# Accumulations of 1092 columns in pieces of 512, 512 and 68 instead of three of 364, in a two-layer streaming trunk

### What is the reference?

```python
def conv_ffn(h, buf, w_up, conv_w, conv_b, w_down):
    u, new_buf = causal_dwconv(h @ w_up, buf, conv_w, conv_b)      # 1024 -> 6144
    g, val = jnp.split(u, 2, axis=-1)
    return (jax.nn.gelu(g) * val) @ w_down, new_buf                # 3072 -> 1024

def trunk(x, ...):
    for layer in range(DEPTH):                                     # 2
        hn = rmsnorm(x, norm_mix[layer])
        y = lru_mixer(hn, ...) if layer == 0 else rwkv7_mixer(hn, ...)
        x = x + y
        hn = rmsnorm(x, norm_ffn[layer])
        x = x + conv_ffn(hn, ...)
    return rmsnorm(x, norm_final), states
```

### Which lines change?

Each product of 1092 columns is made in pieces of 512, 512 and 68 columns. The accumulator is a contiguous stretch of 1092 columns over three PSUM banks, where before it was three stretches of 364 columns, each at the start of a bank. The instructions that read accumulators address them as one flat row. The last down product of each feed-forward block, which is made in two passes, keeps pieces of 364 columns. The 68 columns of the sums of squares move to another place in their bank. The number of matmuls stays as it was.

```diff
--- before.py
+++ after.py
@@ -35,6 +35,7 @@
 HIST = SAMPLE - 1
 CH = 3
 CW = COLS // CH
+PIECES = [slice(0, 512), slice(512, 1024), slice(1024, COLS)]
 PAD = 4
 ROW = PAD + COLS
 CHUNK = 64
...
@@ -251,13 +252,15 @@
         assert o <= c_at, (o, c_at)
 
         PS = ctx.enter_context(nc.psum_tensor("PS", [P, 8, 512], F32))
-        ACC = [PS[:, 0:3, 0:CW], PS[:, 3:6, 0:CW]]
+        FLAT = PS[:, :, :].rearrange("p b c -> p (b c)")
+        ACC = [FLAT[:, 0:COLS], FLAT[:, 1536:1536 + COLS]]
+        PART = [PS[:, 0:3, 0:CW], PS[:, 3:6, 0:CW]]
         PAIR = PS[:, 3:5, :].rearrange("p b c -> p (b c)")
 
         def sum_parts(m):
 
             spare = 3 * (m % 2) + 2
-            return [(PS[:, spare, CW:CW + COLS - 1024], 1024, COLS), (PS[:, 6, :], 0, 512), (PS[:, 7, :], 512, 1024)]
+            return [(PS[:, spare, 256:256 + COLS - 1024], 1024, COLS), (PS[:, 6, :], 0, 512), (PS[:, 7, :], 512, 1024)]
 
         names = """raw_in dma_w0 dma_w1 dma_vec dma_const dma_x0 dma_x1 dma_x2 dma_x3 dma_x4 dma_x5 dma_x6 dma_x7 dma_gw0 dma_gw1 dma_fp0 dma_fp1 dma_fs0 dma_fs1
             dma_spill0 dma_spill1 dma_spill2 dma_lr0 dma_lr1 dma_lr2 dma_lr3 dma_lr4 dma_in0 dma_in1 dma_in2 dma_pq0 dma_pq1 dma_pq2 dma_pair dma_sin dma_const2 dma_state
...
@@ -308,9 +311,6 @@
 
         def row2(t):
             return t.rearrange("p (j c) -> p j c", j=2)
-
-        def row3(t):
-            return t.rearrange("p (j c) -> p j c", j=CH)
 
         def tails(t, keep):
...
@@ -582,8 +582,8 @@
 
                 if f:
                     act.wait_ge(*t.at("post", 6 * f))
-                evacuate(m, row3(LR), ACT.Sigmoid, bias=vec("ga_b", f))
-                evacuate(m + 1, row3(LI), ACT.Sigmoid, bias=vec("gx_b", f))
+                evacuate(m, LR, ACT.Sigmoid, bias=vec("ga_b", f))
+                evacuate(m + 1, LI, ACT.Sigmoid, bias=vec("gx_b", f))
 
             def decay(f):
...
@@ -1302,8 +1302,8 @@
                     if before:
                         before()
                     for q, (a, b) in enumerate(((wh, xh), (wh, xl), (wl, xh))):
-                        for j in range(CH):
-                            mm = pe.matmul(acc[:, j, :], a, b[:, j * CW:(j + 1) * CW],
+                        for cols in PIECES:
+                            mm = pe.matmul(acc[:, cols], a, b[:, cols],
                                            start=(i == 0 and q == 0), stop=(i == len(blocks) - 1 and q == 2))
                     if after:
                         mm.then_inc(*t.made(after))
...
@@ -1354,8 +1354,8 @@
                 for q in range(2):
                     if m + q >= 2:
                         pe.wait_ge(*t.at(f"taken{(m + q) % 2}", (m + q) // 2))
-                    for j in range(CH):
-                        mm = pe.matmul(ACC[(m + q) % 2][:, j, :], GW[f % 2][:, q, :], U[f % 2][:, j * CW:(j + 1) * CW],
+                    for cols in PIECES:
+                        mm = pe.matmul(ACC[(m + q) % 2][:, cols], GW[f % 2][:, q, :], U[f % 2][:, cols],
                                        start=True, stop=True)
                     mm.then_inc(*t.made("acc_ready"))
...
@@ -1393,7 +1393,7 @@
                             c, r = 2 * (d % 4) + k, 2 * ((STEPS - 1) % 2) + k
                             for q, (wt, p) in enumerate(((WH[w], PH), (WH[w], PL), (WL[w], PH))):
                                 for j in range(a, z):
-                                    mm = pe.matmul(ACC[m % 2][:, j, :], wt[:, c, :], p[:, r, j * CW:(j + 1) * CW],
+                                    mm = pe.matmul(PART[m % 2][:, j, :], wt[:, c, :], p[:, r, j * CW:(j + 1) * CW],
                                                    start=(k == 0 and q == 0), stop=(k == 1 and q == 2))
                         mm.then_inc(*t.made("acc_ready"))
                         m += 1
...
@@ -1438,8 +1438,8 @@
                                                    (WH[s][:, k, :], HSL, 2), (sh, HSL, 1))):
                         if q == 0 and i == 4:
                             pe.wait_ge(*t.next("h_lo1"))
-                        for j in range(CH):
-                            mm = pe.matmul(acc[:, j, :], w, x[:, k, j * CW + c:(j + 1) * CW + c],
+                        for cols in PIECES:
+                            mm = pe.matmul(acc[:, cols], w, x[:, k, cols.start + c:cols.stop + c],
                                            start=(k == 0 and i == 0), stop=(k == KT - 1 and i == 5))
                     if k == KT - 1:
                         mm.then_inc(*t.made("acc_ready"))
...
@@ -1455,11 +1455,11 @@
                 for q in range(2):
                     pe.wait_ge(*t.at(f"taken{(m + q) % 2}", (m + q) // 2))
                 for i, (w, r) in enumerate(((WH[s], 0), (WH[s], 1), (WL[s], 0))):
-                    for j in range(CH):
+                    for cols in PIECES:
                         for q in range(2):
-                            mm = pe.matmul(ACC[(m + q) % 2][:, j, :], w[HALF[q], f, :], TR[HALF[q], r, j * CW:(j + 1) * CW],
+                            mm = pe.matmul(ACC[(m + q) % 2][:, cols], w[HALF[q], f, :], TR[HALF[q], r, cols],
                                            start=(i == 0), stop=(i == 2))
-                            if i == 2 and j == CH - 1:
+                            if i == 2 and cols is PIECES[-1]:
                                 mm.then_inc(*t.made("acc_ready"))
                 m += 2
             n += 1
...
@@ -1813,7 +1813,7 @@
             def take(m, d, bias=None):
 
                 dve.wait_ge(*t.at("acc_ready", m + 1))
-                x = row3(X[:, d, :])
+                x = X[:, d, :]
                 if bias is None:
                     tt(x, ACC[m % 2], x, ALU.add, f"taken{m % 2}", m // 2 + 1)
                 else:
...
@@ -1870,7 +1870,7 @@
             def scaled(out, m):
 
                 dve.wait_ge(*t.at("acc_ready", m + 1))
-                tt(row3(out), ACC[m % 2], row3(RL), ALU.mult, f"taken{m % 2}", m // 2 + 1)
+                tt(out, ACC[m % 2], RL, ALU.mult, f"taken{m % 2}", m // 2 + 1)
 
             def lru_conv(f):
                 copy(UB[:, PAD - 3:PAD], DV[:, 9:12, f], "hist")
...
@@ -1976,13 +1976,13 @@
 
                 for d in range(KT):
                     dve.wait_ge(*t.at("acc_ready", m + 1))
-                    tt(row2(X[:, d, WIDE]), ACC[m % 2][:, 0:2, :], row2(X[:, d, WIDE]), ALU.add, f"taken{m % 2}", m // 2 + 1)
+                    tt(row2(X[:, d, WIDE]), PART[m % 2][:, 0:2, :], row2(X[:, d, WIDE]), ALU.add, f"taken{m % 2}", m // 2 + 1)
                     m += 1
                     if d >= 2:
                         wide_added(d - 1)
                 for d in range(KT):
                     dve.wait_ge(*t.at("acc_ready", m + 1))
-                    tt(X[:, d, LAST], ACC[m % 2][:, 2, :], X[:, d, LAST], ALU.add, f"taken{m % 2}", m // 2 + 1)
+                    tt(X[:, d, LAST], PART[m % 2][:, 2, :], X[:, d, LAST], ALU.add, f"taken{m % 2}", m // 2 + 1)
                     m += 1
                     if d == 0:
                         wide_added(KT - 1)
...
@@ -2013,7 +2013,7 @@
                             if s == 0 and j == 0 and q == 0:
                                 dve.wait_ge(*t.next("rstd"))
                             dve.wait_ge(*t.at("acc_ready", m + 1))
-                            tt(row3(ub[:, PAD:ROW]), ACC[m % 2], row3(RS), ALU.mult, f"taken{m % 2}", m // 2 + 1)
+                            tt(ub[:, PAD:ROW], ACC[m % 2], RS, ALU.mult, f"taken{m % 2}", m // 2 + 1)
                             copy(ub[:, PAD + HIST - 1:PAD + SAMPLE], v[:, 4:6], "hist")
                             copy(FS[b][:, 2 * j + q, :, :], tails(ub[:, PAD:], 2), "kept")
                             conv(ub, out, [v[:, c:c + 1] for c in range(3)], v[:, 3:4],
```

More of the change, by code:

```diff
@@ L611, in _ @@
                 if k == 3:
-                    evacuate(m, row3(T[:, 0, PAD:ROW]), ACT.Copy)
+                    evacuate(m, T[:, 0, PAD:ROW], ACT.Copy)
                 if k >= 5:
@@ L618, in _ @@
             run(DV[:, 13, 0:1], CO[:, 0:1], ACT.Ln, "primed")
-            evacuate(m + 1, row3(LS[0]), ACT.Copy)
+            evacuate(m + 1, LS[0], ACT.Copy)
             w_hi(3, m + 2)
@@ L779, in _ @@
             half_acc = lambda h: ACC[m % 2][HALF[h]]
-            run(row3(lora)[HALF[0]], half_acc(0), ACT.Tanh, "lora")
-            run(row3(lora)[HALF[1]], half_acc(1), ACT.Copy, f"taken{m % 2}", n=m // 2 + 1)
+            run(lora[HALF[0]], half_acc(0), ACT.Tanh, "lora")
+            run(lora[HALF[1]], half_acc(1), ACT.Copy, f"taken{m % 2}", n=m // 2 + 1)
             mix_hi(m + 1, KT - 1)
-            evacuate(m + 1, row3(lora_g), ACT.Sigmoid)
+            evacuate(m + 1, lora_g, ACT.Sigmoid)
             run(TR[:, 0, 0:COLS], lora, ACT.Copy, "lora_hi")
@@ L798, in spill @@
                     act.wait_ge(*t.at(f"dma_spill{b}", (spills - 2) // 3))
-                evacuate(m, row3(row), func, bias=bias)
+                evacuate(m, row, func, bias=bias)
                 if t.latest:
@@ L815, in _ @@
```

(4 more changed lines are left out.)

### What does the profiler show before the change?

The page is one execution under the profiler, slowest core; times in us unless marked ns, Lnnn a source line. Parts: engine busy times, 40 slices in busy tenths (PEclk is TensorE's granted clock), DMA queues, the critical chain, the costliest instruction groups (busy, mean ns, idle before and its releaser), DMA issues.

```text
span 3144.1 us, 66739 instructions
## 1 busy us (share of the span) xinstructions
PE 3010.5 (96%) x29234; PEld 2891.6 (92%) x29234; DVE 1805.6 (57%) x1884; ACT 1023.8 (33%) x1281; POOL 965.1 (31%) x549
## 2 busy tenths in 40 slices
PE   8999999999999997889998999998999999999998
PEld 7899999999999997889997777887999999999997
DVE  7766765555656557512206777773566555565657
ACT  6533411111111113633326667764311111111113
POOL 1322223222222223313314555552132322222221
PEclk9999999999999999999998999999999999999999
DMA  3111111111111111242232222213111111111111
GB/s 107 46 44 41 39 44 41 48 48 41 48 41 48 41 48 34 81 174 86 90 110 73 70 69 71 75 48 102 41 48 41 41 48 48 41 48 41 48 41 71
DMA packets 88684, 185.66 MB, mean 59 GB/s; under 512 B 29024, under 2 KB 53088, under 8 KB 88416
## 3 DMA queue, kind: packets, MB, share of 16 engines
q1 hardware_dynamic: 81504, 154.73, 15.6%
q10 hardware_dynamic: 6912, 26.84, 2.1%
HBM read 145.01 MB, written 36.53 MB: 58 GB/s over the span
## 4 chain that ended last, share of the span: by engine, by line
PE 78%; DVE 14%; ACT 5%; issue 1%; POOL 1%; DMA 1%; DVEq 0%; SPq 0%; ACTq 0%; POOLq 0%
PE PS L1306 64%; PE PS L1516 10%; DVE T L1764 3%; DVE X L1764 2%; DVE T L1779 2%; PE PS L1442 2%; ACT T L512 2%; DVE BK L1764 1%; DVE HL L1774 1%; ACT L512 1%; DVE G L1764 1%; PE PS L1396 1%; DVE T L1774 1%; ACT UV L512 1%; PE PS L1358 1%
## 5 line engine op out<-in xcount | busy, mean ns | idle before, releaser
L1089 POOL TENSOR_TENSOR WL<-RAW,WH 128x1024 fp32r<-128x1024 f32 x204 | 496.0, 2432 | 1393.4 <-ACT WH L512 1389.5
L1306 PE MATMUL PS<-HH,WH 128*128 128x364 f32 x3456 | 771.8, 331 | 31.9 <-DVE HL L1774 12.7
L1306 PE MATMUL PS<-HH,WL 128*128 128x364 f32 x3456 | 767.4, 330 | 0.0
L1306 PE MATMUL PS<-HL,WH 128*128 128x364 f32 x3456 | 764.3, 330 | 0.0
L1306 PEld LDWEIGHTS PS<-HH,WH 128*128 128x128 f32 x3456 | 601.1, 189 | 41.5 <-issue 15.8
L1306 PEld LDWEIGHTS PS<-HH,WL 128*128 128x128 f32 x3456 | 605.7, 189 | 0.0
L1306 PEld LDWEIGHTS PS<-HL,WH 128*128 128x128 f32 x3456 | 603.0, 189 | 0.0
L512 ACT ACTIVATE WH<-RAW 128x1024 fp32r<-128x1024 f32 x204 | 216.7, 1062 | 825.9 <-PE PS L1306 809.6
L1764 DVE TENSOR_TENSOR T<-PS,T 128x1092 f32<-128x1092 f32 x110 | 142.6, 1296 | 552.4 <-PE PS L1306 535.6
L1764 DVE TENSOR_TENSOR X<-PS,X 128x1092 f32<-128x1092 f32 (+2 forms) x240 | 292.8, 1220 | 235.1 <-PE PS L1306 216.6
L1306 PE MATMUL PS<-PH,WH 128*128 128x364 f32 x1248 | 278.2, 331 | 10.2 <-DVE X L1764 5.2
(11 more groups left out here) (191 smaller groups left out, 3458.8 us busy)
## 6 DMA issues: line engine op xcount, KB each, us to landing
RAW<-weights SPq DMA_DIRECT2D x204, 512.0 KB, 3.3
scratch<-T ACTq DMA_DIRECT2D x31, 546.0 KB, 3.1
scratch<-SR ACTq DMA_DIRECT2D x14, 546.0 KB, 2.9
X<-xT SPq DMA_DIRECT2D x8, 546.0 KB, 7.7
T<-scratch_m SPq DMA_DIRECT2D x8, 512.0 KB, 3.7
KK<-scratch SPq DMA_DIRECT2D x16, 192.0 KB, 2.9
LW<-scratch SPq DMA_DIRECT2D x16, 192.0 KB, 2.8
AA<-scratch SPq DMA_DIRECT2D x16, 192.0 KB, 3.2
```

Of the source, the lines that this page charges most:

```text
L1089: pool.tensor_tensor(out, full, hi, ALU.subtract).then_inc(*t.made(event))
L1306: mm = pe.matmul(acc[:, j, :], a, b[:, j * CW:(j + 1) * CW], start=(i == 0 and q == 0), stop=(i == len(blocks) - 1 and q == 2))
```

### How long did it take before?

| | |
|---|---|
| time, median of two runs | 3139.86 us (3139.32 and 3140.39) |
| span of the profiled execution | 3144.1 us |
| TensorE matmul (PE) busy | 3010.5 us, 96%, 29234 instructions |
| TensorE weight load (PEld) busy | 2891.6 us, 92%, 29234 instructions |
| VectorE (DVE) busy | 1805.6 us, 57% |
| ScalarE (ACT) busy | 1023.8 us, 33% |
| GpSimd (POOL) busy | 965.1 us, 31% |
| chain of waits, by engine | PE 78%, DVE 14%, ACT 5%, others 3% |

### Faster or slower?

New time over old: 1.1046, so slower.

| | before | after |
|---|---|---|
| time, median | 3139.86 us | 3469.46 us |
| ratio to before, 95% interval | | 1.1046 (1.1014 to 1.1078) |
| span of the profiled execution | 3144.1 us | 3467.6 us |
| PE busy | 3010.5 us | 3359.3 us |
| span less PE busy | 133.6 us | 108.3 us |

What follows compares the result with a forecast made beforehand. TensorE was taken to bound the kernel: a product costs 522 ns against 500, 22 x 4704 = 103 us more, and 3140 + 103 = 3243 us, range 3145 to 3500; slower by over 2% given 0.68.

Steps and rivals of the forecast that it cites:

- TensorE bounds the kernel, and nearly all of the added time reaches the end: Whole kernel: TensorE is busy 96% of the span, so nearly every nanosecond added to an accumulation step lands on the end.
- The count, 4704 products with matmuls and loads unchanged in number: Two largest matmul families: 3456 + 1248 = 4704 products of 1092 columns, three matmuls each; matmuls, weight loads and columns unchanged.
- A 512-column piece takes 228 to 234 ns: Each long piece of a split product: 213 + 15 = 228 ns, or 512 x 0.457 = 234 ns.
- The two readings behind the range: Matmul time beyond 2.4 GHz columns: some nanoseconds per matmul (about 15), or a column feed limited to about 0.457 ns.
- The short piece costs 60 ns: 68-column piece of each product: 28 ns of columns cannot cover the next weight load; 60 ns taken from an existing pass.
- The alternative priced at 110 ns, about 3480 us: Worse case for the 68-column piece: 110 ns, a product 566 to 578 ns, kernel about 3480 us; no chance of its own.
- the floor of 166 ns for any load with its matmul: Worse case in every product: no load with its matmul under 166 ns, kernel about 3580 us; no chance of its own.
- the no-change case: Split products: the extra 15 ns shrinks with the piece, a product stays 500 ns, kernel 3140 us; within 2% given 0.29.
- Evacuations do not move: Evictions of accumulators, with transfers and the middle's chunk work: claimed to move little; no size given.

### Why was the prediction wrong: the short piece was priced at 60 ns, and it costs 107?

The direction was right, slower, and the size was not: 3243 us was forecast, 3469 measured. That is 330 us more than before where 103 were expected; the stated range, 3145 to 3500 us, was wide enough to hold it.

**Main cause.** Each of the 29234 matmuls has a weight load of its own. At the full granted clock, loads follow each other at a distance of at least about 107 ns for 128 weight columns, and in steady work a load starts only when the matmul ahead of its own starts. A piece of 364 or 512 columns lasts longer than that and hides the load completely. A piece of 68 columns takes 28 ns at 2.4 GHz and does not. So each product has one exposed load, and it takes 574 ns (2 x 233 + 107) where three equal pieces took 500. Over the 4704 products of the mixers' and feed-forward blocks' large matrices that is about 350 us of TensorE time. The run in which the piece behind the short one loads only 64 weight columns shows it: 51 ns less for each such product, 3280.8 us instead of 3469.5. With the short piece's own load halved instead, the time stayed at 3469.3 us. The rule of the Trainium skill, page "TensorE: Matmul & The Clock Gate", section "LDWEIGHTS (loading the stationary operand)", is a load time of the number of weight columns divided by 1.2, in ns: 107 for 128 columns and 53 for 64. At the full granted clock the distances between loads agree, with 107 ns for one short piece and 51 less at 64 columns; the record of a single load is longer, 0.19 us. In a stretch at a granted clock of 0.50 the distance was 0.21 us, twice the figure of that rule, and there the measurement decides.

**TensorE bounds the kernel, and nearly all of the added time reaches the end: right.** PE's busy time rose by 348.8 us and the time by 329.6. The 25 us between the two growths of the profiled runs are vector work that hides behind longer accumulations.

**The count, 4704 products with matmuls and loads unchanged in number: right.** 29234 of each, before and after.

**A 512-column piece takes 228 to 234 ns: right.** With the short pieces left out it took 233 ns in the up products and 230 in the down products, against 213 for the columns alone at 2.4 GHz. The two readings behind the range, a few ns for each matmul or a column feed limited to about 0.457 ns, are not told apart for good: 233 / 512 = 0.455 ns fits the second, 230 lies between them. At half the clock 364 columns took 304 to 307 ns against 303 for the columns alone, so next to no extra was seen, and why is open. It is worth at most some 10 ns a product here.

**The short piece costs 60 ns: this step failed, and with it the size.** That it is too short to cover the next weight load was right; the price was not. The 60 ns came from two starts of 68-column passes in the sums of squares, 36.17 and 36.23 us. But a start in the matmul records is not the start of the stream of columns. A piece whose weights are still being loaded already shows a start, and then lasts longer: after the change the piece behind each short one starts only 0.03 us after it and lasts 0.47 us instead of 0.40. The distance from load to load doesn't have this fault. The weight loads of the same passes, in the trace of the kernel before, in three windows (in brackets, the idle time before):

```profile
36.17 0.30 PEld L1338 LDWEIGHTS PS<-T,CO 128*128 128x128 f32 x2
...
36.28 0.30 PEld L1338 LDWEIGHTS PS<-T,CO 128*128 128x128 f32 x2
...
36.83 0.19 PEld L1338 LDWEIGHTS PS<-T,CO 128*128 128x128 f32 x1 [0.24 <-issue]
```

Two merged loads last 0.30 us where one lasts 0.19, so that the next starts 0.11 us on, in both of the first rows. The load-to-load distance was there before the change, and it was the price. The 60 ns were most likely the columns of that pass and no load at all: the loads at 36.39 and 36.83 stand one pass of 512 columns apart, 0.44 us or 0.86 ns a column at a granted clock of 1.00, and 68 such columns are 58 ns (an estimate from these rows). The changed products stream a column in 0.455 ns, and there the next record starts 0.03 us after the short one. With 107 ns in the sum in place of 60, a product takes 563 to 575 ns, 63 to 75 more than before, and the time comes to 3436 to 3493 us; the measured 3469 lies in it.

**The alternative priced at 110 ns, about 3480 us, was named and set aside: that was the case that held.** It rested on the start of the matmul behind the second short pass, 0.11 us on, and the loads bear it out at two places, while the 60 ns stood on one start. Neither the floor of 166 ns for any load with its matmul held, nor the no-change case, in which the extra time shrinks with the piece. The floor's time was also added up wrongly: two pieces of 228 to 234 ns and one of 166 are 622 to 634 ns a product and 3714 to 3770 us, not 3580.

**Evacuations do not move: right.** 1296 ns for the commonest one, from a flat row as from three stretches.

### What carries over to other kernels?

In these runs every matmul loads its own weights, and its price is the larger of its columns' time and the load of its successor: 107 ns for 128 weight columns. With the short piece made 224 columns long, the kernel took 3473 us against 3469, so the longer piece filled that time at no cost. Cut a row that doesn't fit a whole number of banks into equal pieces, not into full banks and a remainder: 3 x 364 columns had no exposed load, 512 + 512 + 68 had one in each product. To price a short matmul from a trace, take the distance between weight loads, not the distance from its start to the next start.

### What did the runs show of the hardware?

- A 68-column piece and a 224-column piece cost the same between two pieces of 512, 107 ns, when each is followed by a load of 128 weight columns at the full granted clock: a product took 574.3 ns with the one and 574.7 with the other.
- At half the clock such a load takes twice as long. In the kernel after, where the granted clock was 0.50, two merged loads last 0.54 us and one 0.33, which puts them 0.21 us apart; a product takes 1.07 us (2337.58 to 2338.65), where it took 0.92 before. In order: the clock (PE busy and instructions, granted clock, DMA share, GB/s), PE, the loads.

```profile
2336.60:2338.80 2.20, 2.20 (x7) 0.50 0.60 155
```
```profile
2337.58 1.26 PE L1306 MATMUL PS<-HL,WH 128*128 128x512 f32 x3
2338.65 1.20 PE L1306 MATMUL PS<-HH,WL 128*128 128x512 f32 x2
```
```profile
2337.51 0.33 PEld L1306 LDWEIGHTS PS<-HL,WH 128*128 128x128 f32 x1
...
2337.51 0.54 PEld L1306 LDWEIGHTS PS<-HL,WH 128*128 128x128 f32 x2
```

- A record of a matmul can start 0.03 us after the start of its own weight load, and its duration then holds the rest of the load: 0.47 us against 0.39 to 0.40 for the same shape behind a long piece.
- Full-height weight loads (128 rows) hide behind running matmuls that use all 128 rows as well: with the load of each short piece, which follows a 512-column one, halved, 216 us of loading went and the time did not move.
- Accumulators that lie flat over three banks are read by VectorE at the speed of three separate stretches, 1296 ns for 128 x 1092.
